# Expert blocks of 32 rows on four column tiles, in place of 64 rows on two

## The edit

A block has 32 rows. Each product of the expert part is cut into four column tiles of 32 columns, each for a quarter of the output columns: 2 x 256 columns of the w1 product (one PSUM bank instead of two), 256 columns of the w2 product and of the gather. Elementwise work in a block is on 256 columns instead of 512. The addition to the sums is cut into eight products with 32 rows of stationary data, in two rounds of four with a semaphore between them; the gather of the next block moves between the rounds. The table of blocks is computed with three wide vector operations instead of a loop of short ones. Up to eight blocks an expert are possible instead of four. Two semaphores of the early part are merged into one.

```diff
-    SLOTS = 64
+    SLOTS = 32
     NBLK = T // SLOTS
+    QU = P // SLOTS
+    QW = D // QU
+    QK = KD // QU
...
-        HG, HL = SC
+        HB = SC[0]
...
                 for s in range(TT):
-                    for half in range(2):
-                        last = mm(XB[64 * half:64 * half + 64, :], onehot[:, s, :],
-                                  ntok[:, s, half * HD:(half + 1) * HD],
-                                  start=(s == 0), stop=(s == TT - 1), tile_position=(0, 64 * half),
+                    for q in range(QU):
+                        last = mm(XB[SLOTS * q:SLOTS * (q + 1), 0:QW], onehot[:, s, :],
+                                  ntok[:, s, q * QW:(q + 1) * QW],
+                                  start=(s == 0), stop=(s == TT - 1), tile_position=(0, SLOTS * q),
                                   skip_group_check=True)
...
+            def quarter_out(q):
+                return HB[SLOTS * q:SLOTS * (q + 1), :].rearrange("p (g n) -> p g n", g=2)
+
+            def two_halves(rows, q):
+
+                return rows.rearrange("p (g q n) -> p g q n", g=2, q=QU)[:, :, q, :]
...
-            def add_block(tiles):
-
-                for s in tiles:
-                    for half in range(2):
-                        last = mm(ACC[s][half][:, :], GT[64 * half:64 * half + 64, s * P:(s + 1) * P],
-                                  ysb[64 * half:64 * half + 64, :], start=False, stop=False,
-                                  tile_position=(64 * half, 0), skip_group_check=True)
-                return last
+            def add_quarter(s, q):
+
+                return mm(ACC[s][q // 2][:, (q % 2) * QW:(q % 2 + 1) * QW],
+                          GT[SLOTS * q:SLOTS * (q + 1), s * P:(s + 1) * P], ysb[SLOTS * q:SLOTS * (q + 1), :],
+                          start=False, stop=False, tile_position=(SLOTS * q, 0), skip_group_check=True)
+
+            def add_first():
+
+                for s, q in ((0, 0), (0, 2), (1, 1), (1, 3)):
+                    last = add_quarter(s, q)
+                last.then_inc(half_added, 1)
...
                 for k in range(KD):
 
                     chunk_arrived(k)
-                    for q, bank in enumerate((HG, HL)):
-                        for half in range(2):
-                            last = mm(bank[64 * half:64 * half + 64, :], xgT[:, k % 4, k // 4, :],
-                                      weights(k, q * D + half * HD, q * D + (half + 1) * HD),
-                                      start=False, stop=(k == KD - 1), tile_position=(0, 64 * half),
-                                      skip_group_check=True)
+                    for q in range(QU):
+                        last = mm(quarter_out(q), xgT[:, k % QK, k // QK, :], two_halves(weights(k, 0, 2 * D), q),
+                                  start=False, stop=(k == KD - 1), tile_position=(0, SLOTS * q),
+                                  skip_group_check=True)
...
-                gather(num + 1)
                 with pe.If(num < 2):
+                    gather(num + 1)
                     init_sums()
                 with pe.If(num > 1):
                     pe.wait_ge(y_copied, num)
                     pe.wait_ge(gt_copied, num)
-                    add_block(range(TT))
+                    add_first()
+                    gather(num + 1)
+
+                    pe.wait_ge(half_added, num)
+                    for s, q in ((0, 1), (0, 3), (1, 0), (1, 2)):
+                        add_quarter(s, q)
...
-                    for half in range(2):
-                        last = mm(YB[64 * half:64 * half + 64, :], actT[:, k % 4, k // 4, :],
-                                  weights(ch, (k % 2) * D + half * HD, (k % 2) * D + (half + 1) * HD),
-                                  start=(k == 0), stop=(k == KD - 1), tile_position=(0, 64 * half),
+                    for q in range(QU):
+                        last = mm(YB[SLOTS * q:SLOTS * (q + 1), 0:QW], actT[:, k % QK, k // QK, :],
+                                  weights(ch, (k % 2) * D + q * QW, (k % 2) * D + (q + 1) * QW),
+                                  start=(k == 0), stop=(k == KD - 1), tile_position=(0, SLOTS * q),
                                   skip_group_check=True)
...
-                    link(ts_(nblk, cnt, SLOTS + 0.5, 1.0, ALU.is_gt, ALU.add))
-                    for b in range(2, NBLK):
-                        link(stt_(nblk, cnt, SLOTS * b + 0.5, nblk, ALU.is_gt, ALU.add))
-                    link(dve.tensor_tensor_scan(upto, nblk, zero, 0.0, ALU.add, ALU.add))
...
+                    link(tt_(over_f, cnt.rearrange("a (o e) -> a o e", o=1).to_broadcast(full), begins, ALU.is_gt))
+                    link(dve.tensor_reduce(more, over_f.rearrange("a b e -> a e b"), AX, ALU.add))
+                    link(dve.tensor_tensor_scan(upto, more, one_, 0.0, ALU.add, ALU.add))
...
-                ts_(glu, HG[:, :], LIMIT, None, ALU.min).then_inc(glu_min, 1)
-                ts_(lin, HL[:, :], LIMIT, -LIMIT, ALU.min, ALU.max)
+                ts_(glu, HB[:, 0:QW], LIMIT, None, ALU.min).then_inc(glu_min, 1)
+                ts_(lin, HB[:, QW:2 * QW], LIMIT, -LIMIT, ALU.min, ALU.max)
```

More of the change, by code:

```diff
@@ L225, in hybrid_block @@
         cntf = view("m", 4 * NE, 1).rearrange("p (a e) -> p a e", a=4)
+        over_f = view("m", (NBLK - 1) * NE, 1).rearrange("p (b e) -> p b e", e=NE)
         assert used["m"] <= min(16 * T, EXTRA // 2 * RW)
@@ L238, in hybrid_block @@
         sel_e = view("m", SLOTS, NE)
[L239 to L246, removed]
+        xg = view("m", QW)
+        xgT = view("m", QW).rearrange("p (m h s) -> p m h s", m=QK, h=QU)
+        glu = view("m", QW)
+        lin = view("m", QW)
+        sgm = view("m", QW)
+        act_t = view("m", QW)
+        actT = view("m", QW).rearrange("p (m h s) -> p m h s", m=QK, h=QU)
+        ysb = view("m", QW)
         GT = view("m", T)
@@ L250, in hybrid_block @@
         gate = view("m", TT * NE).rearrange("p (s e) -> p s e", s=TT)
-        iota_f = view("m", NBLK * 2 * SLOTS).rearrange("p (b a n) -> p b a n", b=NBLK, a=2)
+        iota_f = view("m", NBLK * SLOTS).rearrange("p (b n) -> p b n", b=NBLK)
         top8 = sb("top8", [P, TT, 8])
@@ L307, in hybrid_block @@
         c_in = sem("c_in")
-        turned_c = sem("turned_c")
+        params_turned = sem("params_turned")
         params_done = sem("params_done")
@@ L326, in hybrid_block @@
         var_ml, std_ml = sem("var_ml"), sem("std_ml")
-        turned_small = sem("turned_small")
         small_copied = sem("small_copied")
@@ L424, in hybrid_block @@
         y_copied = sem("y_copied")
+        half_added = sem("half_added")
         added = sem("added")
@@ L647, in _ @@
             pool.wait_ge(merged_done, 1)
-            pool.iota(iota_f, pattern=[[SLOTS, NBLK], [0, 2], [1, SLOTS]], base=0, channel_multiplier=0,
+            pool.iota(iota_f, pattern=[[SLOTS, NBLK], [1, SLOTS]], base=0, channel_multiplier=0,
                       allow_small_or_imprecise_dtypes=True).then_inc(iota_made, 1)
@@ L703, in small_rows @@
                 pe.wait_ge(c_in, 16 * 3)
-                tr(SC[0][:, 0:3 * KD], craw[0:3 * KD, :], ident[0:3 * KD, 0:3 * KD]).then_inc(turned_c, 1)
+                tr(SC[0][:, 0:3 * KD], craw[0:3 * KD, :], ident[0:3 * KD, 0:3 * KD]).then_inc(params_turned, 1)
             def params():
@@ L712, in params @@
                 tr(OB[1][:, 96:104], cwraw[0:8, P:2 * P], ident[0:8, 0:8])
-                tr(OB[1][:, 104:108], ngraw[0:MH, :], ident[0:MH, 0:MH]).then_inc(turned_small, 1)
+                tr(OB[1][:, 104:108], ngraw[0:MH, :], ident[0:MH, 0:MH]).then_inc(params_turned, 1)
             def ada(item):
@@ L1014, in init_sums @@
                                   start=True, stop=False, skip_group_check=True)
+                    if s == 0:
+                        last.then_inc(half_added, 1)
                 last.then_inc(sums_begun, 1)
@@ L1079, in gather @@
                 for s in range(TT):
-                    for half in range(2):
-                        last = mm(XB[64 * half:64 * half + 64, :], onehot[:, s, :],
-                                  ntok[:, s, half * HD:(half + 1) * HD],
-                                  start=(s == 0), stop=(s == TT - 1), tile_position=(0, 64 * half),
+                    for q in range(QU):
+                        last = mm(XB[SLOTS * q:SLOTS * (q + 1), 0:QW], onehot[:, s, :],
+                                  ntok[:, s, q * QW:(q + 1) * QW],
+                                  start=(s == 0), stop=(s == TT - 1), tile_position=(0, SLOTS * q),
                                   skip_group_check=True)
                 last.then_inc(gathered, 1)
+            def quarter_out(q):
+                return HB[SLOTS * q:SLOTS * (q + 1), :].rearrange("p (g n) -> p g n", g=2)
+            def two_halves(rows, q):
+                return rows.rearrange("p (g q n) -> p g q n", g=2, q=QU)[:, :, q, :]
             def turn_gathered():
-                for m in range(4):
```

(69 more changed lines are left out.)

## The program it belongs to

```python
def moe_ffn(x, w_router, b_router, w1, b1, w2, b2):      # 256 tokens, 32 experts
    logits = x @ w_router + b_router
    top_v, top_i = lax.top_k(logits, 4)
    gate = softmax(top_v)
    # for each expert e, over the tokens that chose it:
    hcat = xb @ w1[e] + b1[e]                            # 1024 -> 2048
    glu = minimum(hcat[:, :1024], 7.0)
    lin = clip(hcat[:, 1024:], -7.0, 7.0)
    act = glu * sigmoid(1.702 * glu) * (lin + 1.0)
    y = act @ w2[e] + b2[e]                              # 1024 -> 1024
    # the output of a token is the sum of gate * y over its four experts
```

## Baseline

| what | before |
|---|---|
| time, median of 3 runs | 1445.03 us (1443.22 to 1447.81) |
| span of the profiled execution | 1445.3 us |
| TensorE busy | 1329.6 us (92%) |
| VectorE busy / ScalarE busy | 314.3 us / 214.3 us |
| DMA | 466.24 MB, mean 323 GB/s |
| expert weight loads | 384 of 1024 KB |
| product with w1 (L1135) | 2240 matmul passes, 514.2 us busy |
| product with w2 (L1174) | 1120 passes, 250.8 us busy |
| gather (L1081), bias (L1096) | 75.0 us, 73.0 us busy |
| addition to the sums (L1105) | 39.5 us + 35.9 us busy |

### Its profile

How to read it: one execution, slowest core, us unless ns; L and a number is a source line. 1 busy time by engine, 2 the same in 40 slices (tenths; PEclk the granted TensorE clock), 3 DMA queues, 4 the chain that set the end, 5 groups by cost and what they waited for, 6 DMA issues and landing times.

```text
span 1445.3 us, 17579 instructions
## 1 busy us (share of the span) xinstructions
PE 1329.6 (92%) x6216; PEld 578.9 (40%) x6217; DVE 314.3 (22%) x722; ACT 214.3 (15%) x396; POOL 14.6 (1%) x41
## 2 busy tenths in 40 slices
PE   4999999996999799997997999799799989979996
PEld 1887677752333233332332333233233323323332
DVE  1154221334112121121211122111112111212213
ACT  2022221102111111111111111111111101101111
POOL 3000000000000000000000000000000000000000
PEclk9999999996899899998999999999999999989998
DMA  9995444434899958399999999999999999999450
GB/s 341 296 377 175 149 143 178 175 125 184 335 406 418 400 202 320 148 404 366 400 415 407 390 401 414 399 406 418 400 409 415 416 396 411 418 395 406 184 233 29
DMA packets 108211, 466.24 MB, mean 323 GB/s; under 512 B 15652, under 2 KB 35240, under 8 KB 72232
## 3 DMA queue, kind: packets, MB, share of 16 engines
q1 hardware_dynamic: 107128, 462.49, 81.7%
q0 software_dynamic: 496, 1.26, 0.3%
q10 hardware_dynamic: 480, 0.79, 0.2%
HBM read 463.47 MB, written 1.05 MB: 321 GB/s over the span
## 4 chain that ended last, share of the span: by engine, by line
PE 91%; issue 5%; DMA 2%; DVE 1%; ACT 1%; SPq 0%; DVEq 0%; ACTq 0%
PE SC L1135 35%; PE PJ L1174 17%; PE PJ L672 8%; PE SC L1096 5%; PE PJ L1081 4%; PE PT L1105 3%; PE PJ L678 2%; PE OB L1105 2%; PE PJ L930 2%; PE PJ L1089 2%; DMA stage<-in_ada_w_dram 2%; PE OB L728 1%; PE SC L848 1%; PE PJ L1159 1%; PE OB L953 1%
## 5 line engine op out<-in xcount | busy, mean ns | idle before, releaser
L1135 PE MATMUL SC<-stage 128*64 128x512 f32 x2240 | 514.2, 612 | 68.9 <-issue 66.4
L1135 PEld LDWEIGHTS SC<-stage 128*64 128x64 f32 x2240 | 175.1, 141 | 402.5 <-issue 402.5
L1174 PE MATMUL PJ<-stage 128*64 128x512 f32 x1120 | 250.8, 601 | 0.0
L1772 DVE TENSOR_SCALAR stage<-SC 128x512 f32<-128x512 f32 x35 | 24.2, 692 | 665.1 <-PE SC L1135 665.1
L1174 PEld LDWEIGHTS PJ<-stage 128*64 128x64 f32 x1120 | 77.8, 138 | 171.4 <-issue 171.4
L672 PE MATMUL PJ<-nT,stage 128*128 128x256 f32 x512 | 116.0, 386 | 2.2 <-DVE nT L1487 2.2
L672 PEld LDWEIGHTS PJ<-nT,stage 128*128 128x128 f32 x512 | 97.2, 192 | 24.0 <-issue 11.1
L1389 ACT ACTIVATE stage<-stage 128x512 f32<-128x512 f32 x35 | 22.0, 630 | 477.7 <-DVE stage L1772 477.7
L1081 PE MATMUL PJ<-ntok,stage 128*64 128x512 f32 x288 | 75.0, 604 | 0.1
L1096 PE MATMUL SC<-stage 32*64 32x512 f32 x288 | 73.0, 626 | 0.0
L1395 ACT ACTIVATE stage<-PJ 128x512 f32<-128x512 f32 x35 | 20.9, 597 | 294.7 <-PE PJ L1174 294.7
(11 more groups left out here) (316 smaller groups left out, 765.3 us busy)
## 6 DMA issues: line engine op xcount, KB each, us to landing
stage<-in_exp_w_dram SPq DMA_DIRECT2D x384, 1024.0 KB, 10.3
stage<-in_ada_w_dram SPq DMA_DIRECT2D x24, 1024.0 KB, 10.8
stage<-in_w_in_dram SPq DMA_DIRECT2D x19, 1024.0 KB, 9.8
stage<-in_w_out_dram SPq DMA_DIRECT2D x4, 1024.0 KB, 4.9
stage<-in_w_in_dram SPq DMA_DIRECT2D x8, 256.0 KB, 5.1
stage<-in_w_up_nsa_dram SPq DMA_DIRECT2D x1, 2048.0 KB, 9.1
stage<-in_w_up_ml_dram SPq DMA_DIRECT2D x1, 2048.0 KB, 7.8
xres<-in_x_dram SPq DMA_DIRECT2D x1, 1024.0 KB, 16.1
```

What stands on the lines that cost most here:

```text
L1135: last = mm(bank[64 * half:64 * half + 64, :], xgT[:, k % 4, k // 4, :], weights(k, q * D + half * HD, q * D + (half + 1) * HD), start=Fal ...
L1174: last = mm(YB[64 * half:64 * half + 64, :], actT[:, k % 4, k // 4, :], weights(ch, (k % 2) * D + half * HD, (k % 2) * D + (half + 1) * HD ...
```

## Forecast, written ahead of the run

Expert-weight transfers were taken to bound the kernel: 47 us of lost transfer regained and 15 us of tail saved, less perhaps 5 us given back, made 1445 - 57 = 1388 us, range 1355 to 1432.

## Measured

Run time stayed within half a per cent, up by 0.45%.

| | before | after |
|---|---|---|
| time, median of 15 runs each | 1445.03 us | 1452.12 us (1449.5 to 1453.39) |
| ratio | | 1.0045 (95% interval 1.0033 to 1.0058) |
| span of the profiled execution | 1445.3 us | 1450.0 us |
| TensorE busy | 1329.6 us | 1125.7 us |
| blocks | 35 | 47 (3008 passes of the w1 product / 64) |

A forecast was written before the change was run, and what follows sets the result against it.

The forecast's parts named there:

- from 423 us on the kernel before waits for weights, at about 404 GB/s: Expert part: transfers at 404 to 407 GB/s set the pace, TensorE partly idle; 32 experts' weights need about 997 us.
- 77 us of transfer time are lost before, where three experts have two blocks: Two stretches of the old kernel, shares 0.56 for 108 us and 0.60 for 72 us, cost 48 + 29 us.
- a block takes 17 us, and there are 48: Expert blocks: 17 us each instead of 27.7 us, from four column tiles running abreast; 48 blocks guessed instead of 35.
- other side: Slower outcome (0.09): weight loads hold 256-column passes, 50 blocks of 21 us make TensorE bound, 1050 against 971 us; about 1470 us.
- 48 x 17 = 816 us of TensorE against 997 us of transfers: Expert part: TensorE's total stays below the transfers'; two 17 us blocks almost hide behind one expert's 31 us of weights.
- three blocks of a large expert cost 30 us of lost transfer, and 47 us come back: Three large experts: some 50 us of blocks each, partly hidden by four spare slots, lose about 10 us each; 77 - 30 = 47.
- the tail behind the last weights gets 15 us shorter: End of the kernel: one or two short blocks replace backlog after the last weights, saving some 15 us.

## Looking back

### Why the prediction was wrong

**Main cause.** The forecast was 1388 us, a gain of 57 us; the kernel went from 1445.0 us to 1452.1 us. It loses what it gains because TensorE stands idle between blocks, 226 us in all where the kernel before had 66 us, and for most of that it waits for its own instructions. The longer block body makes an expert without an extra block jump over 396 instructions instead of 276. TensorE then stands idle for about 6.9 us, for 13.4 us where the loop jumps back as well, and the product that runs ahead of the jump hides less of it (3.7 us instead of 7.1 us). With half the static code, one body per expert in a loop, and the same 47 blocks, the kernel took 1380.5 us. With that, and 408 instructions an expert added that never run, it took 1450.9 us. With 120 such instructions in the branch of the extra block, the kernel before went from 1445.3 us to 1537.9 us.

That these are loads of code is read from the instruction queue: 131 packets in the changed kernel, 38 with one body, 131 again with the dead code, and 99 before, 115 with dead code. The times fit too. In the changed kernel, 19 of the 20 experts with one block start behind such a wait, and each time a packet of this queue landed 1.5 to 1.7 us before the product that ended it. For the wait from 748.2 to 755.2 us the view of the queue is:

```profile
q8 instruction: 1, 0.02, 0.9%
```

The Trainium skill, page "Advanced Engine Details and Errata", section "ISA Cache", gives lines of 16 KB, 256 instructions, and 128 KB of them on TensorE. By that, as an estimate, the 480 instructions of dead code in the loop of the kernel before are 1.9 lines, 15 in its eight passes, and the 960 instructions that the eight bodies of the changed kernel have more than those of the kernel before are 3.75 lines, 30 in eight passes. The traces agree: 115 - 99 = 16 and 131 - 99 = 32 packets more, and 2.15 MB in 131 packets are 16.4 KB each. By the 128 KB, as an estimate, four bodies of 396 instructions (6.2 lines) stay and eight (12.4 lines) don't. The traces agree in the main: with one body per expert 24 packets came from 340 to 748 us and none from then to 1360 us, while the changed kernel loaded 13 to 17 in every pass. That the code of the one-body kernel was there only after three passes stays open.

About 50 of the 226 us are steps into extra blocks and from them to the main block. In six of these waits up to 720 us, of 2.6 to 3.6 us each, no instruction packet moved. They go with the empty turns of the loop over extra blocks, which has seven turns instead of three; no run changed their number alone. So the parts of code, hiding and empty turns in the loss of the changed kernel are not separated.

**Step: from 423 us on the kernel before waits for weights, at about 404 GB/s.** The rate was near, the wait was misread. The transfers ran at share 1.00, but TensorE never waited for a weight chunk there, and the chain that ended last was its own (page of the kernel before, part 4):

```profile
PE 91%; issue 5%; DMA 2%; DVE 1%; ACT 1%; SPq 0%; DVEq 0%; ACTq 0%
```

Both kept the same pace, 31.1 us an expert from 663 to 1285 us, and when dead code gave TensorE 69 us of waits and 25 us of slower work, the time rose by 93 us. Transfers do bound the kernel once TensorE is fast enough. With every expert cut to one block they ran at share 1.01 from 360 to 1290 us and the kernel took 1329.3 us.

**Step: 77 us of transfer time are lost before, where three experts have two blocks.** Right as read. But the changed kernel loses 83 us between 360 and 720 us (share 0.77), and more after 1368 us.

**Step: a block takes 17 us, and there are 48.** Both were close: 47 blocks, 15.0 us each where they follow without a gap. The first product took 110 ns a pass (7.1 us) and the second 57 ns (3.7 us, below the 4 to 7 us of the forecast), so weight loads didn't hold the short passes, as the feared other side had it.

**Step that failed: "48 x 17 = 816 us of TensorE against 997 us of transfers".** The sum took TensorE's time as blocks times block length and put nothing between the blocks. The kernel before showed seven waits of 7.5 to 7.9 us without a releaser, in its page as 66.4 us of "issue" beside the w1 product; they were no term of the sum, and it wasn't asked what they would do with more code, shorter products and more turns of the loop. Measured, the term was 226 us, plus the slower clock behind most waits: 8.5 to 9.8 us for the first product instead of 7.1. Because of it the expert with two blocks that starts at 398.95 us took 42.6 us, up to the next expert's first product at 441.55 us, instead of the 34 us of the forecast, and 31 us of transfers can't hide that.

**Step: three blocks of a large expert cost 30 us of lost transfer, and 47 us come back.** In the changed kernel they didn't come back: the last weights landed 21 us later than before. With one body per expert the kernel took 1380.5 us, near the forecast of 1388 us, but that is no proof of the step. The transfers still lost 47 us between 360 and 720 us there (share 0.87), where two waits of 8.4 us at the jump back remained, and they ran at 410 GB/s instead of 404 from 720 to 1340 us, worth some 9 us as an estimate.

**Step: the tail behind the last weights gets 15 us shorter.** Right: it went from 46 us to 29 us.

**The way to the other side** was named as slow 256-column passes with a block of 21 us. The time did end on the other side, and by another mechanism.

### What to carry to other kernels

Look at idle time with the cause "issue" before a change that adds instructions: unrolled copies, both arms of a branch and finer tiles all make static code, and 120 instructions an expert that never run cost 93 us here. Where a branch skips a body of hundreds of TensorE instructions, write one body in a loop with a run-time trip count instead of a copy for the rare case, and read the packets of the instruction queue to see if the loop stays loaded. Such a loop has no empty turns either. Add the time between blocks to the sum, and ask which engine is behind when it falls: the same 224 us of waits were free without extra blocks.

### What was not expected of the hardware

- A jump over 276 TensorE instructions showed no wait in the kernel before, behind a product of 7.1 us that could hide one; over 396 it cost 6.9 us behind a product of 3.7 us, and 3.9 us behind one of 7.1 us. The back edge of the loop cost 7.8 us before. With one body per expert the back edge had its wait twice only, 8.41 us at 487.0 us and 8.34 us at 649.7 us, and none in the later passes.
- The waits come while the weight transfers run at full share (411 GB/s in the 7.09 us before 755.21 us). Whether the instruction packets are late because they share the DMA engines with the weights wasn't tried.
- There were waits inside a block too: the first product that began at 775.29 us broke off after 17 passes for 3.32 us, and an instruction packet landed 1.4 us before it went on.
- Float32 passes on four column tiles of 32 columns took 110 ns each for 512 columns of moving data, half of the 217 ns on two tiles of 64, and 57 ns for 256 columns.
